# Row blocks 4 to 7 of a hybrid decoder layer transposed by DMA instead of by TensorE

## What was changed

Row blocks 4 to 7 are transposed into hT by DMA like 8 to 15 are; TensorE's transposes of them and ScalarE's copies of the result are gone. Block 1's first projection and the scalings of row blocks 6 and 7 wait for the transfers in place of the transposes. In VectorE's order the scaling of row block 6 moves behind the residual of unit (3, 0), and that of row block 7 behind the residual of unit (0, 1). The load of final_g moves from before all of this to between the transfers of row blocks 5 and 6.

```diff
--- before.py
+++ after.py
@@ -234,7 +234,7 @@
         for b in range(1, 4):
             UNITS[b] = [(gs, h) for gs in range(4 * b, 4 * b + 4) for h in range(2)]
         ALL_UNITS = UNITS[0] + UNITS[1] + UNITS[2] + UNITS[3]
-        HALVES = [(gs, h) for gs in range(4) for h in range(2)] + [16] + list(range(4, 8))
+        HALVES = [(gs, h) for gs in range(4) for h in range(2)] + [16]
         BG = [(x, g) for b in range(4) for x in GROUP[b] for g in GS_DOWN]
         BJ = [(x, j) for b in range(4) for j in range(4) for x in GROUP[b]]
         PB = [(b, g) for b in range(4) for g in GS_DOWN]
@@ -252,14 +252,14 @@
         pe_out = Count(sem("pe_out"), ALL_UNITS)
 
         a_sq = Count(sem("a_sq"), SQ)
-        a_ev = Count(sem("a_ev"), SUBS[:9])
+        a_ev = Count(sem("a_ev"), SUBS[:5])
         a_ch = Count(sem("a_ch"), [c for c in CHUNKS if c[1] in ("v", "zb", "u", "za")])
         a_t1 = Count(sem("a_t1"), BJ)
 
         d_init = Count(sem("d_init"), ["zeros", "halo"])
         d_sc = Count(sem("d_sc"), ["in"])
         d_g = Count(sem("d_g"), [0, 1])
-        d_xs = Count(sem("d_xs"), HALVES + list(range(8, 16)))
+        d_xs = Count(sem("d_xs"), HALVES + list(range(4, 16)))
         d_ev = Count(sem("d_ev"), range(4))
         d_ch = Count(sem("d_ch"), [c for c in CHUNKS if c[1] in ("c", "b")])
         d_pl = Count(sem("d_pl"), BG)
@@ -297,7 +297,7 @@
 
         def flipped(gs):
 
-            return m_flip[(gs + 1) % 2], 16 * ((gs - 8) // 2 + 1)
+            return m_flip[(gs + 1) % 2], 16 * ((gs - 4) // 2 + 1)
 
         def x_landed(gs):
             return (m_xs, 16) if gs == 16 else (m_x[gs % NXS], 16 * (gs // NXS + 1))
@@ -390,7 +390,7 @@
                 pe.wait_ge(m_w[piece], 16)
                 if kind == "v":
                     for gs in ([16] if b == S else range(4 * b, 4 * b + 4)):
-                        if 8 <= gs < 16:
+                        if 4 <= gs < 16:
                             pe.wait_ge(*flipped(gs))
                             continue
                         pe.wait_ge(a_ev.sem, a_ev.n(gs))
@@ -484,16 +484,12 @@
                     project(S, kind, j)
             project_out_first(0)
             pool_map_sample()
-            transposes(4, 1)
             project_out(2, 0)
-            transposes(5, 0)
             project_out(3, 0)
             project_out(16, 0)
             project_out(0, 1)
             project_out(1, 1)
-            transposes(6, 1)
             project_out(2, 1)
-            transposes(7, 0)
             project_out(3, 1)
             project_out(16, 1)
             for b in range(1, 4):
@@ -625,14 +621,10 @@
                     square("x", 5)
                 elif j == 3:
                     square("x", 6)
-            evacuate(4)
             square("x", 7)
-            evacuate(5)
             square("h", 0)
             square("h", 1)
-            evacuate(6)
             square("h", 2)
-            evacuate(7)
             square("h", 3)
             square("h", 16)
             for b in range(1, 4):
@@ -659,10 +651,10 @@
             def normalise(gs, q):
                 m = rows(gs)
                 dve.wait_ge(p_rx.sem, p_rx.n(gs))
-                if gs in range(10, 16):
+                if gs in range(6, 16):
                     dve.wait_ge(*flipped(gs - 2))
                 else:
-                    dve.wait_ge(pe_tr.sem, pe_tr.n((2, 1) if gs == 16 else (3, 1) if gs == 4 else 16 if gs == 5 else gs - 2))
+                    dve.wait_ge(pe_tr.sem, pe_tr.n((2, 1) if gs == 16 else (3, 1) if gs == 4 else 16))
                 t.scalar_tensor_tensor(out=xsb[q][0:m, :], in0=xtile(gs)[0:m, :], scalar=rx[0:m, gs:gs + 1],
                                        in1=gb[0:m, :], op0=ALU.mult, op1=ALU.mult).then_inc(d_xs.up(gs), 1)
 
@@ -795,11 +787,11 @@
             for g in GS_DOWN:
                 pool_out(S, g, pW[:, g * 64:(g + 1) * 64], (S, "all"))
             residual(2, 0)
+            residual(3, 0)
             normalise(6, 1)
-            residual(3, 0)
-            normalise(7, 0)
             residual(16, 0)
             residual(0, 1)
+            normalise(7, 0)
             residual(1, 1)
             out_norm(0)
             residual(2, 1)
@@ -940,7 +932,10 @@
                 b = gs // 4
                 c0 = (gs % 4) * 128
                 sp.wait_ge(d_xs.sem, d_xs.n(gs))
-                sp.wait_ge(pe_ch.sem, pe_ch.n((b - 2, "b", 3)))
+                if b > 1:
+                    sp.wait_ge(pe_ch.sem, pe_ch.n((b - 2, "b", 3)))
+                else:
+                    sp.wait_ge(pe_g.sem, pe_g.n(1))
                 t.dma_start_transpose(out=hT[b % 2][:, :, c0:c0 + 128],
                                       in_=xsb[(gs + 1) % 2][:, :]).then_inc(m_flip[(gs + 1) % 2], 16)
 
@@ -961,7 +956,11 @@
             sp.wait_ge(m_w[7], 16)
             load_x(6)
             load_x(7)
+            flip(4)
+            flip(5)
             t.dma_start(out=fgb[:], in_=fg_d).then_inc(m_fg, 16)
+            flip(6)
+            flip(7)
             store_y(0)
             store_y(1)
             load_x(8)
```

## The program it belongs to

```python
def _mixer(h, conv_buf, pool_buf, n_past, w_in, conv_w, pool_w, pool_scale, w_out):
    proj = jnp.einsum('bsd,de->bse', h, w_in)
    b_g, c_g, u, z_a, v, z_b = jnp.split(proj, [...], axis=-1)
    cu = c_g * u
    up = jnp.concatenate([conv_buf, cu], axis=1)
    yc = sum(conv_w[k] * up[:, k:k + s] for k in range(3))
    y_a = b_g * yc * jax.nn.silu(z_a)
    vp = jnp.concatenate([pool_buf, v], axis=1)
    # per channel group: trailing mean over 2, 4, 8 or 16 tokens
    pooled = mean - v
    pooled = jnp.einsum('bsgc,gcd->bsgd', pooled, pool_w)
    y_b = pooled * pool_scale * jax.nn.silu(z_b)
    return jnp.einsum('bse,ed->bsd', jnp.concatenate([y_a, y_b], axis=-1), w_out)

h = rmsnorm(x, norm_g)
y = rmsnorm(x + _mixer(h, ...), final_g)
# also returned: the last conv inputs (cu) and the last pooling inputs (v)
```

## Baseline

| what | value |
|---|---|
| median of 3 runs | 269.17 us |
| the profiled execution's own time | 267.94 us |
| its span (slowest core) | 266.4 us |
| spans of the eight cores | 264.9 to 266.4 us |
| TensorE matmul busy | 251.3 us (94%) |
| VectorE busy | 164.2 us (62%) |
| ScalarE busy | 96.7 us (36%) |
| GpSimd busy | 93.9 us (35%) |

### Profiler output for the unedited kernel

The page is one execution under the profiler, slowest core; times in us unless marked ns, Lnnn a source line. Parts: engine busy times, 40 slices in busy tenths (PEclk is TensorE's granted clock), DMA queues, the critical chain, the costliest instruction groups (busy, mean ns, idle before and its releaser), DMA issues.

```text
span 266.4 us, 4385 instructions; the slowest of 8 cores (264.9 to 266.4 us)
## 1 busy us (share of the span) xinstructions
PE 251.3 (94%) x1348; PEld 116.2 (44%) x1348; DVE 164.2 (62%) x271; ACT 96.7 (36%) x179; POOL 93.9 (35%) x139
## 2 busy tenths in 40 slices
PE   6869998999998999999999999999999999999980
PEld 2234554555444444444444444444444444444430
DVE  1662576566895734788867527888766327656473
ACT  2553332344244736143213452442134332222231
POOL 1579875002113398611012588110023980000121
PEclk9999999999999999999999999999999999999996
DMA  5999999999900886122202870222213200000033
GB/s 125 251 201 163 170 166 202 205 204 209 204 26 0 316 265 176 35 46 41 39 0 118 271 241 6 39 42 43 39 76 142 104 0 0 0 0 3 1 157 157
DMA packets 18424, 29.88 MB, mean 112 GB/s; under 512 B 11361, under 2 KB 12513, under 8 KB 17634
## 3 DMA queue, kind: packets, MB, share of 16 engines
q1 hardware_dynamic: 16146, 21.09, 26.4%
q0 software_dynamic: 2256, 8.52, 19.2%
HBM read 26.78 MB, written 9.24 MB: 135 GB/s over the span
## 4 chain that ended last, share of the span: by engine, by line
PE 78%; DMA 13%; DVE 2%; issue 2%; ACT 1%; POOL 1%; SPq 1%; POOLq 0%; ACTq 0%; DVEq 0%
PE pP L400 56%; PE pO L441 11%; PE pP L441 10%; DMA w_in_bf<-w_in 9%; DMA xt<-xp 4%; PE pW L410 1%; ACT junk L527 1%; PE pT L373 1%; DVE xt L752 1%; DVE xsb L666 0%; DVE xt L759 0%; SPq L936 0%; POOL rx L850 0%; ACT hT L540 0%; DVE xsb L676 0%
## 5 line engine op out<-in xcount | busy, mean ns | idle before, releaser
L400 PE MATMUL pP<-hT,w_in_bf 128*128 128x512 bf16 x768 | 171.8, 379 | 1.7 <-DMA w_in_bf<-w_in 1.0
L400 PEld LDWEIGHTS pP<-hT,w_in_bf 128*128 128x128 bf16 x768 | 73.8, 98 | 88.0 <-issue 2.3
L527 ACT ACTIVATE junk<-xt 128x1024 bf16<-128x1024 f32 x32 | 33.8, 1056 | 49.6 <-DVE xt L752 42.0
L847 POOL TENSOR_SCALAR rh<-ssh 128x1 f32<-128x1 f32 (+1 forms) x17 | 4.2, 245 | 98.4 <-ACT junk L527 98.4
L593 ACT ACTIVATE A<-cu_ext,consts_sb 128x512 f32<-128x512 f32 x16 | 11.6, 724 | 52.2 <-DVE cu_ext L721 49.8
L441 PE MATMUL pP<-w_out_bf,mix 128*128 128x512 bf16 x128 | 29.3, 379 | 0.0
L441 PE MATMUL pO<-w_out_bf,mix 128*128 128x512 bf16 x128 | 29.2, 379 | 0.0
L759 DVE SCALAR_TENSOR_TENSOR xt<-xt,rh,fgb 128x1024 f32<-128x1024 f32 x16 | 21.8, 1360 | 5.9 <-POOL rh L850 5.9
L880 POOL TENSOR_TENSOR s2buf<-v_ext 128x526 f32<-128x526 f32 (+3 forms) x16 | 22.9, 1433 | 1.7
L847 POOL TENSOR_SCALAR rx<-ssx 128x1 f32<-128x1 f32 (+1 forms) x17 | 3.9, 227 | 55.6 <-ACT junk L527 55.3
L732 DVE SCALAR_TENSOR_TENSOR A<-cu_ext,consts_sb,A 128x512 f32<-128x512 f32 x16 | 12.0, 752 | 14.9 <-ACT A L593 14.9
(11 more groups left out here) (87 smaller groups left out, 213.2 us busy)
## 6 DMA issues: line engine op xcount, KB each, us to landing
xt<-xp SPq DMA_DIRECT2D x16, 512.0 KB, 6.6
yp<-xt SPq DMA_DIRECT2D x16, 512.0 KB, 2.7
w_in_bf<-w_in POOLq DMA_DIRECT2D x4, 1024.0 KB, 27.3
w_out_bf<-w_out POOLq DMA_DIRECT2D x2, 1024.0 KB, 34.5
w_in_bf<-w_in POOLq DMA_DIRECT2D x4, 256.0 KB, 7.6
w_in_bf<-w_in POOLq DMA_DIRECT2D x2, 512.0 KB, 10.3
fgb<-fg SPq DMA_DIRECT2D x1, 512.0 KB, 29.5
v_ext_s<-sp SPq DMA_DIRECT2D x1, 480.0 KB, 15.1
```

Source lines behind the costliest of these rows:

```text
L400: ins = t.matmul(bank[:, 0:n], lhsT=w_in[:, off + kc * width:off + kc * width + 128], rhs=hT_of(b)[:, kc, 0:n], start=(kc == 0), stop=(kc ...
L527: t.activation(out=junk[0:m, :], in_=src[0:m, :], func=AF.Square, accum_out=dst[0:m, gs:gs + 1]).then_inc(a_sq.up((kind, gs)), 1)
```

## Timing with the edit

The edit saved 0.74% of the run time.

The changed kernel took 267.38 us (median of 18 runs) against 269.77 us for the kernel before (18 runs): ratio 0.9926, 95% interval 0.9908 to 0.9945. By the ratio it is faster by 0.7%, some 2.0 us. Two of the runs before and one of those after took 303 to 312 us, the one after with four cores at a granted clock of 0.82 to 0.83; the ratio is estimated without such runs, and so it is not the quotient of the two medians (0.991, or 2.4 us).

The account below looks back on a forecast made before the run. The prediction took TensorE to bound the kernel: 3.5 us off for the transposes and their waits, 0.3 us given back for a late transfer, 269.17 - 3.2 = 266.0 us, range 265.0 to 267.8 us.

Parts of the forecast that it names:

- The term for the stretch: TensorE between block 0's last projection and block 1's first: transposes and waits cost 3.7 us of 21.26 us; 3.5 us taken off.
- The step that failed: Behind block 0's output units: VectorE's and ScalarE's work moves forward too, so no new wait is forced on block 1.
- The allowance for a late transfer: DMA transposes before block 1's first projection: 0.3 us given back for a transfer a little late.
- The way to a slower kernel: Transposes queue behind w_out's tail and final_g, 6 to 7 us each; last lands near 92 us: about 271.5 us.

## Looking back

### Why the prediction was right in direction and range and too large in size

The prediction was 266.0 us, 3.2 us less than before, from 265.0 to 267.8 us; measured were 267.38 us, by the ratio of 0.9926 about 2.0 us less. That a second measurement of the same kernel gave 3.2 us, the very forecast, is luck: the stages took the same time in both, and by them the change is worth 1.9 us.

**The main cause.** TensorE's stretch of output units between block 0 and block 1 was on the path, and taking four sets of transposes and their waits out of it made it 3.38 us shorter (21.26 to 17.88 us, mean of eight cores). But 1.44 us of that were given back in block 1, whose projections went from 42.31 to 42.82 us and whose output units from 13.87 to 14.80 us. TensorE got to block 1 about 3.4 us earlier; VectorE's and GpSimd's chain behind block 0, which ends in block 1's last mix (the mixer output that block 1's output units multiply by w_out), came forward by 1.8 us only. TensorE then waited 0.82 us for that mix, on each of the eight cores. From block 2's first projection on, both kernels took 112.4 us. So the change is worth 1.9 us to every core.

**The term for the stretch was right.** The prediction took 3.7 us for the transposes and the waits around them, by pricing ten output units at block 1's 1.73 us each, and 3.5 us of it as won. 3.38 us were won. The two units of the sample took 1.85 us each from start to start, and so 0.1 us more than the price of block 1's units.

**The step that failed** was the sentence that VectorE's and ScalarE's work behind the units moves forward too, so that no new wait is forced on block 1. It moved forward, by half (1.8 of 3.4 us), and GpSimd's share of that chain was not counted at all. The reason, as the timelines show it, is in VectorE's order at the tail of block 0. Timeline of VectorE in the changed kernel, core 0:

```profile
83.26 0.68 DVE L744 TENSOR_TENSOR xt<-pP,xt 128x512 f32<-128x512 f32 x1
84.26 1.28 DVE L751 SCALAR_TENSOR_TENSOR xt<-xt,rh,fgb 128x1024 f32<-128x1024 f32 x1 [0.32 <-POOL rh L842]
85.47 0.68 DVE L744 TENSOR_TENSOR xt<-pO,xt 128x512 f32<-128x512 f32 x1
86.47 1.29 DVE L751 SCALAR_TENSOR_TENSOR xt<-xt,rh,fgb 128x1024 f32<-128x1024 f32 x1 [0.32 <-POOL rh L842]
```

A residual, a wait of 0.32 us for GpSimd's 1/rms (which itself waits for ScalarE's square of an earlier residual), a final scaling, the next residual: 2.2 us for each row block, although TensorE had ended the unit of each of these residuals before. TensorE makes a unit in 1.73 us. Before, the transposes slowed TensorE to about 2.1 us for a unit (21.26 us for ten), so VectorE kept up: its last residual began 0.2 us after TensorE had gone on to block 1 (89.17 against 88.99 us). Now it begins 2.0 us after (87.67 against 85.63 us). The sample's square, its 1/rms and then GpSimd's window sums of block 1 hang on that residual, and with them all that follows. No run changed the order of residuals and final scalings at that tail, so that this pace is the reason is read from the timelines and not tested by itself. The kernel before already showed that there was no room: block 1's last mix was done 0.1 us before TensorE was ready for it, and the matmul behind it started about 0.05 us late. No list of waits shows that; it has to be read from the end of one instruction and the start of the other.

**What shows the cause.** With two moves in the order of VectorE, ScalarE and GpSimd (the sample's last steps behind block 1's first window sums; block 1's last pooling difference and first scaling behind its first convolution) added to the change, the wait for the mix fell from 0.82 to 0.23 us and the three stages (block 0's output units, block 1's projections, block 1's output units) to 74.44 us, from 75.50 us after and 77.44 us before. The first of these moves alone, made in the kernel before, did nothing: ratio 1.0003 (0.9973 to 1.0033). With the second move alone, two cores whose granted clock fell to 0.81 in block 1's projections came 0.9 us later to its output units than the other six, and all eight took the same 75.0 us for the three stages: in block 1 TensorE was not last. The remaining 0.4 us of the loss was not brought back by any run.

**The allowance for a late transfer** (0.3 us) wasn't needed. The four transfers landed in 3.1 us (median); on core 2 the last was issued by 85.4 us, so it had landed by about 88.5 us, and TensorE went on to block 1 at 89.1 us without a wait for it.

**The way to a slower kernel**, that the transfers would queue behind the load of w_out and final_g and take 6 to 7 us each, didn't come: the transposes took the 3.1 us that they took in the quiet stretches, and final_g, loaded between them, landed in 4.1 us. With final_g loaded ahead of all four transposes the three stages took the same 75.50 us, so its place is worth nothing.

**The page and the median.** In the profile after, the slowest core's span was 267.0 us against 266.4 us before, although every core had won 1.9 us. The difference is the start: block 0's output units started at a mean of 69.55 us in that profile, at 67.79 us in a second profile of the same kernel and at 67.86 us before. A change of 2 us is to be read stage by stage, on every core.

**The price of a transpose.** The Trainium skill, page "VectorE: DVE Perf Modes", section "The three transpose paths", gives 390 ns for a 128x128 bf16 transpose on TensorE and 1309 ns by DMA. The Trainium skill, same page, section "Rules for kernel authors", prefers TensorE where a destination in PSUM will do. By these figures the change would look like a loss. The traces differ in size: eight such transposes in a row took TensorE 0.45 to 0.61 us, and one DMA transpose of all eight took 3.1 us to land. They agree that DMA is the slower way. What decides is whose path the time is on: 3.38 us were won in the stretch by the slower way, since TensorE was last there and the DMA engines had room (their busy share over the stretch was 0.52 on core 2, the four transposes included).

### What to carry to other kernels

Taking work off the busiest engine is worth its time only up to the point where the next chain is last: before pricing it, look up in the kernel before how much earlier each result that the engine asks for is ready, also where no wait is shown. Ask of each follower what sets its own pace (here 2.2 us for a row block on VectorE against 1.73 us for a unit on TensorE), since it comes forward by its own pace and not by that of the engine that feeds it. When a result is smaller than what the start scatters by, sum the stages of all cores between fixed points of the program.

### What the runs showed of the hardware

A short wait at the start can cost more than itself. On core 2 in the first profile after, TensorE waited 2.24 us for weights and then worked at a lower clock for some microseconds. Timeline of TensorE there, the stages of block 0's projections around it:

```profile
45.42 2.82 PE L400 MATMUL pP<-hT,w_in_bf 128*128 128x512 bf16 x8 [2.24 <-DMA w_in_bf<-w_in]
...
51.22 1.89 PE L400 MATMUL pP<-hT,w_in_bf 128*128 128x512 bf16 x8
```

Busy time by stretch on the same core (the last three columns are granted clock, DMA share and GB/s):

```profile
core 2: us, PE busy (x) PEld busy (x) DVE busy (x) ACT busy (x) POOL busy (x), PEclk, DMA share, GB/s
44.00:50.00 6.00, 4.58 (x21) 2.09 (x22) 2.27 (x7) 0.71 (x2) 0.00 (x0) 0.72 1.04 202
50.00:56.00 6.00, 5.95 (x49) 3.06 (x49) 3.02 (x5) 1.68 (x4) 0.00 (x0) 1.00 1.00 207
```

Eight matmuls took 2.82 us behind the wait and 1.89 us later. The granted clock was 0.72 as the mean of 44 to 50 us (0.56 from 46 to 48 us), a part of it at 1.2 GHz, and 1.00, that is 2.4 GHz, from 50 us on. The two chunks and the pooling map from 45.42 to 51.22 us took 5.80 us; at the later pace (1.96 us from one chunk of block 0 and the sample to the next, 0.22 us for the map) they would have taken 4.14 us. So the wait of 2.24 us cost some 3.9 us of this core's 267.0 us, and it is most of why this core was the slowest. Core 4 of that profile shows the same after a wait of 2.6 us (granted clock 0.89 over 40 to 55 us, as on core 2); core 6 waited 2.5 us and kept 1.00. The runs don't show what tells these apart.

The granted clock can also fall where TensorE has not just waited. In the run with only the second move (block 1's last pooling difference and the scaling of row block 8 behind its first convolution), TensorE of cores 6 and 7 worked on block 0's output units and block 1's projections without a listed wait for another engine or a transfer, and still lost clock for some microseconds near 100 us (timeline of TensorE on core 7, then its busy time by stretch):

```profile
86.71 16.56 PE L400 MATMUL pP<-hT,w_in_bf 128*128 128x512 bf16 x72
...
core 7: us, PE busy (x) PEld busy (x) DVE busy (x) ACT busy (x) POOL busy (x), PEclk, DMA share, GB/s
95.00:97.00 2.00, 2.00 (x11) 0.90 (x10) 0.00 (x0) 1.34 (x2) 1.86 (x2) 1.00 0.72 205
99.00:101.00 2.00, 2.00 (x10) 0.77 (x8) 0.14 (x1) 1.63 (x3) 1.71 (x3) 0.81 0.92 156
```

The 72 matmuls took 16.56 us there and 15.71 us on the cores that kept 1.00. The same two cores dropped to 0.81 near 100 us in the run with both moves; the runs don't show why.
